# A two-layer decoder trunk: first weight chunk of each layer multiplied in f32, small loads reordered, layers written out

## The diff under test

- Chunk 0 is not split. x is copied from PSUM to `x_f32`, and TensorE multiplies the staged f32 weights with it, in two halves of four k each, the first as soon as its rows have landed. The other chunks keep their split.
- At the start only the identity and x are loaded ahead of chunk 0. The other constants follow chunk 1, the small parameters chunk 2, positions chunk 4, router bias and weights chunks 8 and 10. The rotary tables are computed later in layer 0.
- VectorE copies half of x, then splits `w_a`, and then splits x in one instruction. TensorE's order is q, a, k0, z0, z1, k1.
- The low halves of chunks 2, 3 and 4 are made earlier in VectorE's order.
- The hardware loop over the layers is replaced by code for each layer.

```diff
--- before.py
+++ after.py
@@ -436,7 +438,7 @@

         def low(dve, before, c):

-            dve.wait_ge(hi_done, before + (c + 1))
+            dve.wait_ge(hi_done, before // FRONT_CHUNKS * SPLIT + c)
             w = parts(c)
             nc.vector.scalar_tensor_tensor(out=w[:, 1, :, :], in0=staged(c), scalar=W_SCALE,
                                            in1=w[:, 0, :, :], op0=ALU.mult, op1=ALU.subtract).then_inc(split_done, 1)
@@ -467,39 +469,58 @@
                 eng.dma_start(lnp[:, i, :], w[bass.ds(layer, 1), :].partition_broadcast(P)
                               .rearrange("a o e -> a (o e)")).then_inc(signal, 16)

-        SETUP_LOADS = 2 + len(small_params(0))
+        SMALL = 16 * len(small_params(0))
+        SPLIT = FRONT_CHUNKS - 1

         @block.sync
         def _(sp):
             passes_reg = sp.alloc_register("sp_passes")
             sp.reg_mov(passes_reg, 0)
-            sp.dma_start(cst[:, :], constants).then_inc(tables_landed, 16)
-            sp.dma_start(cos[:, :].bitcast(I32), positions[0:1, :].partition_broadcast(P)
-                         .rearrange("a o e -> a (o e)")).then_inc(tables_landed, 16)
-
-            sp.dma_start(w_r[:, :, 0:E], w_router.rearrange("(k p) e -> p k e", p=P)).then_inc(tables_landed, 16)
-            sp.dma_start(x_nat[:, :, :], x[0, :, :].rearrange("(t p) d -> p t d", p=P)).then_inc(setup_landed, 16)
-            for dst, src in small_params(0):
-                sp.dma_start(dst, src).then_inc(setup_landed, 16)
-            sp.dma_start(b_r[:, :], b_router.rearrange("(o e) -> o e", o=1).partition_broadcast(P)
-                         .rearrange("a o e -> a (o e)")).then_inc(setup_landed, 16)
-            with sp.Fori(0, DEPTH) as layer:
-                before = sp.snap(layer * FRONT_CHUNKS)
+            sp.dma_start(cst[:, 0:P], constants[:, 0:P]).then_inc(ident_landed, 16)
+            for t in range(TT):
+                sp.dma_start(x_nat[:, t, :], x[0, t * P:(t + 1) * P, :]).then_inc(x_landed[t], 16)
+
+            def tables(step):
+
+                if step == 1:
+                    sp.dma_start(cst[:, P:CONST_W], constants[:, P:CONST_W]).then_inc(const_landed, 16)
+                elif step == 2:
+                    for dst, src in small_params(0):
+                        sp.dma_start(dst, src).then_inc(small_landed, 16)
+                elif step == 4:
+                    sp.dma_start(cos[:, :].bitcast(I32), positions[0:1, :].partition_broadcast(P)
+                                 .rearrange("a o e -> a (o e)")).then_inc(positions_landed, 16)
+                elif step == 8:
+                    sp.dma_start(b_r[:, :], b_router.rearrange("(o e) -> o e", o=1).partition_broadcast(P)
+                                 .rearrange("a o e -> a (o e)")).then_inc(router_landed, 16)
+                elif step == 10:
+                    sp.dma_start(w_r[:, :, 0:E], w_router.rearrange("(k p) e -> p k e", p=P)).then_inc(router_landed, 16)
+
+            for layer in range(DEPTH):
+                before = layer * FRONT_CHUNKS
                 passes = sp.snap(passes_reg)
                 for c, (w, col, width) in enumerate(front):

                     if c < STAGES:
                         sp.wait_ge(weights_used, place_left(passes, f"r{c}"))
                         apart(sp)
-                    sp.wait_ge(split_done, before + (c + 1))
-                    src = w[:, bass.ds(layer, 1), :, col:col + width].rearrange("p o k c -> p (o k) c")
-                    sp.dma_start(staged(c, width), src).then_inc(landed[c % STAGES], 16)
+                    elif c == STAGES:
+                        sp.wait_ge(chunk_done, before + (1 + STAGES))
+                    else:
+                        sp.wait_ge(split_done, layer * SPLIT + (c - STAGES))
+                    src = w[:, layer:layer + 1, :, col:col + width].rearrange("p o k c -> p (o k) c")
+                    if c == 0:
+                        sp.dma_start(staged(c)[:, 0:4, :], src[:, 0:4, :]).then_inc(first_rows, 16)
+                        sp.dma_start(staged(c)[:, 4:8, :], src[:, 4:8, :]).then_inc(landed[0], 16)
+                    else:
+                        sp.dma_start(staged(c, width), src).then_inc(landed[c % STAGES], 16)
+                    if layer == 0:
+                        tables(c)

                 def load_weights(c):

                     kind, j = PAIR_ORDER[c % PAIR_CHUNKS // 2]
-                    apart(sp)
-                    expert = sp.snap(layer * E + (c // PAIR_CHUNKS * 2 + j))
+                    expert = layer * E + (c // PAIR_CHUNKS * 2 + j)
                     src = expert_v[kind][:, bass.ds(expert, 1), c % 2, :].rearrange("p o c -> p (o c)")
                     if PLACE[c] == "late":
                         for half, dst in enumerate(late):
@@ -594,8 +602,8 @@
                     mm = pe.transpose(bank[:, b, i * P:(i + 1) * P], s, ident)
                 return mm

-            with pe.Fori(0, DEPTH) as layer:
-                before = pe.snap(layer * FRONT_CHUNKS)
+            for layer in range(DEPTH):
+                before = layer * FRONT_CHUNKS
@@ -604,7 +612,7 @@

                 def arrived(c):

-                    pe.wait_ge(split_done, before + (c + 1 + STAGES))
+                    pe.wait_ge(split_done, layer * SPLIT + c)
@@ -642,12 +650,13 @@

                 def x_transposed():
                     for t in range(TT):
-                        pe.wait_ge(x_ready, layer * TT + (t + 1))
+                        if layer == 0:
+                            pe.wait_ge(x_landed[t], 16)
+                        else:
+                            pe.wait_ge(x_ready, (layer - 1) * TT + (t + 1))
                         for c in range(2):
                             ended(f"xT{t}{c}", transposes(4 * c + t, [x_nat[:, t, k * P:(k + 1) * P]
                                                                       for k in range(4 * c, 4 * c + 4)]))
-
-                    pe.wait_ge(dve_done, D("xT11"))
@@ -666,24 +675,48 @@

                 x_transposed()

-                pe.wait_ge(dve_done, D("wa"))
+                def first_chunk():
+
+                    for half in range(2):
+                        if half == 0:
+                            pe.wait_ge(act_done, A("xT10"))
+                            pe.wait_ge(dve_done, D("xT11"))
+                            pe.wait_ge(first_rows, (layer + 1) * 16)
+                        else:
+                            pe.wait_ge(landed[0], layer * (FRONT_CHUNKS // STAGES * 16) + 16)
+                        for j in range(2):
+                            for i in range(2):
+                                m = (2 * j + i) * P
+                                for k in range(4 * half, 4 * half + 4):
+                                    mm = pe.matmul(bank[:, 4 + j, i * TOK:(i + 1) * TOK], staged(0)[:, k, m:m + P],
+                                                   x_f32[:, k, :], start=(k == 0 and i == 0),
+                                                   stop=(k == KT - 1 and i == 1))
+                            if half == 1:
+                                ended(f"q{j}", mm)
+
+                def decay_inputs(j):
+
+                    for i in range(2):
+                        h = 2 * j + i
+                        mm = pe.matmul(bank[:, j, i * TOK:(i + 1) * TOK], w_au[:, h * DK:(h + 1) * DK], aT,
+                                       start=True, stop=True)
+                    ended(f"z{j}", mm)
+
+                first_chunk()
+                pe.wait_ge(act_done, A("x_hi"))
+                pe.wait_ge(dve_done, D("x_lo"))
                 for k in range(KT):
                     for n, (wi, xi) in enumerate(PRODUCTS):
                         mm = pe.matmul(bank[0:RANK, 2, 0:TOK], w_a16[:, wi, k, :], xT[:, k, xi, :],
                                        start=(k == 0 and n == 0), stop=(k == KT - 1 and n == 2))
                 ended("a", mm)
+                arrived(1)
+                ended("k0", two_tiles(6, parts(1), 0, xT))
+                pe.wait_ge(small_landed, (layer + 1) * SMALL)
                 pe.wait_ge(act_done, A("aT"))
-                for j in range(2):
-                    for i in range(2):
-                        h = 2 * j + i
-                        mm = pe.matmul(bank[:, j, i * TOK:(i + 1) * TOK], w_au[:, h * DK:(h + 1) * DK], aT,
-                                       start=True, stop=True)
-                    ended(f"z{j}", mm)
-
-                for c in range(2):
-                    arrived(c)
-                    for j in range(2):
-                        ended(f"{'qk'[c]}{j}", two_tiles(4 + 2 * c + j, parts(c), j, xT))
+                decay_inputs(0)
+                decay_inputs(1)
+                ended("k1", two_tiles(7, parts(1), 1, xT))

                 for c in range(2, 4):
                     arrived(c)
@@ -983,18 +1020,19 @@
             passes_reg = act.alloc_register("act_passes")
             act.reg_mov(passes_reg, 0)

```

(148 more changed lines are left out.)

1 line of the change is left out of this document (removed), and 1 row of the table DVE_PLAN.

## What the kernel has to compute

```python
for i in range(DEPTH):                      # DEPTH = 2
    h = x @ w_in[i]
    q_g, k_g, v_g, r_g, a_g, q_d, k_d, v_d, gate_in = jnp.split(h, SPLIT_POINTS, axis=-1)
    log_a = jax.nn.log_sigmoid((a_g @ w_alpha_up[i]) + b_alpha[i]) / GLA_TAU
    o = gla_chunked(q_g, k_g, v_g, log_a)   # cumulative decay, chunks of 64
...
    y_gla = (o * silu(r_g)) @ w_gla_o[i]
    y_att = dilated_branch(q_d, k_d, v_d, positions) @ w_att_o[i]
...
    x = layer_norm(DN_ALPHA * x + mix, ln1_g[i], ln1_b[i])
    x = layer_norm(DN_ALPHA * x + grouped_moe(x, ...), ln2_g[i], ln2_b[i])   # 16 experts
```

## The kernel as it stood

| what | value |
|---|---|
| time, median of 3 runs | 1610.4 us (1609.38 to 1610.97) |
| the profiled execution | 1609.56 us, span 1607.8 us |
| TensorE busy, VectorE busy, ScalarE busy | 91%, 34%, 32% of the span |
| DMA moved | 512.52 MB, mean 319 GB/s, 425 to 428 GB/s in most of the expert part |
| first weight chunk issued | at 12.40 us |
| low half of a chunk on VectorE, high half on ScalarE | mean 4.42 us, 3.61 us |
| rotary tables on ScalarE: Sin, Abs, Sin; a table load | 0.51, 0.40, 0.51; 1.28 us |
| granted clock of TensorE, 20 to 24, 24 to 28.5, 28.5 to 51 us | 1.00, 0.55, 0.94 |
| the same, 805 to 811, 811 to 820, 820 to 822.5 us | 0.50, 0.52, 1.00 |

### One profiled run, no edit

The page is one execution under the profiler, slowest core; times in us unless marked ns, Lnnn a source line. Parts: engine busy times, 40 slices in busy tenths (PEclk is TensorE's granted clock), DMA queues, the critical chain, the costliest instruction groups (busy, mean ns, idle before and its releaser), DMA issues.

```text
span 1607.8 us, 22919 instructions
## 1 busy us (share of the span) xinstructions
PE 1468.8 (91%) x9278; PEld 812.0 (51%) x9278; DVE 551.0 (34%) x714; ACT 515.4 (32%) x608; POOL 2.3 (0%) x7
## 2 busy tenths in 40 slices
PE   5999998999999989889689999989999999898895
PEld 4678677853344323323266785877534343233331
DVE  5639756640111011011165486456401110111002
ACT  6558777430000000000074686773300000000000
POOL 0000000000000000000000000000000000000000
PEclk9999999999999999999979999999999999999998
DMA  9635643879999999999937256348699999999994
GB/s 306 220 106 175 222 159 120 329 283 383 427 428 425 428 428 427 428 427 428 395 109 261 72 202 221 136 184 315 255 421 427 428 426 428 427 428 427 428 427 185
DMA packets 88048, 512.52 MB, mean 319 GB/s; under 512 B 13136, under 2 KB 13264, under 8 KB 63104
## 3 DMA queue, kind: packets, MB, share of 16 engines
q1 hardware_dynamic: 87360, 508.88, 78.5%
q10 hardware_dynamic: 576, 2.10, 0.3%
HBM read 509.92 MB, written 1.05 MB: 318 GB/s over the span
## 4 chain that ended last, share of the span: by engine, by line
PE 66%; DMA 22%; issue 4%; DVE 4%; ACT 3%; SPq 1%; DVEq 0%; ACTq 0%
PE bank L927 27%; PE bank L623 18%; PE bank L639 9%; DMA ring<-in_w_e_gate 8%; DMA ring<-in_w_e_down 6%; DMA area<-in_w_e_gate 5%; PE bank L914 3%; PE bank L888 3%; DMA area<-in_w_e_up 3%; PE bank L594 2%; PE bank L822 1%; ACT ring L1006 1%; PE bank L792 1%; DVE ring L441 1%; ACT L1100 1%
## 5 line engine op out<-in xcount | busy, mean ns | idle before, releaser
L927 PE MATMUL bank<-ring,area 128*64 128x512 f32 x1952 | 432.8, 595 | 35.5 <-DMA ring<-in_w_e_down 15.1
L623 PE MATMUL bank<-xT,ring 128*128 128x256 f16 x2688 | 308.1, 277 | 17.1 <-ACT lnp L1100 7.7
L623 PEld LDWEIGHTS bank<-xT,ring 128*128 128x128 f16 x2688 | 264.4, 99 | 57.4 <-ACT lnp L1100 9.3
L927 PEld LDWEIGHTS bank<-ring,area 128*64 128x64 f32 x1952 | 137.3, 137 | 308.3 <-issue 251.6
L441 DVE SCALAR_TENSOR_TENSOR ring<-ring 128x4096 f16<-128x4096 f32 x48 | 212.3, 4423 | 90.6 <-ACT ring L1006 90.4
L927 PE MATMUL bank<-area 128*64 128x512 f32 x736 | 166.9, 600 | 17.5 <-DMA area<-in_w_e_up 7.2
L1626 DVE TENSOR_TENSOR area<-bank,area 128x512 f32<-128x512 f32 x32 | 22.1, 692 | 465.5 <-PE bank L927 465.5
L1006 ACT ACTIVATE ring<-ring 128x4096 f16<-128x4096 f32 x48 | 173.4, 3612 | 23.5 <-PE bank L623 19.7
L1612 DVE TENSOR_TENSOR x_nat<-x_nat,bank 128x512 f32<-128x512 f32 x64 | 41.4, 683 | 262.9 <-PE bank L914 262.9
L927 PEld LDWEIGHTS bank<-area 128*64 128x64 f32 x736 | 52.7, 138 | 122.3 <-issue 98.0
L1183 ACT ACTIVATE area<-bank 128x512 f32<-128x512 f32 x32 | 19.1, 597 | 274.7 <-PE bank L594 274.7
(11 more groups left out here) (183 smaller groups left out, 969.6 us busy)
## 6 DMA issues: line engine op xcount, KB each, us to landing
ring<-in_w_e_down SPq DMA_DIRECT2D x42, 2048.0 KB, 33.4
ring<-in_w_e_gate SPq DMA_DIRECT2D x40, 2048.0 KB, 34.1
ring<-in_w_e_up SPq DMA_DIRECT2D x40, 2048.0 KB, 33.0
ring<-in_w_in SPq DMA_DIRECT2D x38, 2048.0 KB, 7.9
area<-in_w_e_gate SPq DMA_DIRECT2D x18, 2048.0 KB, 31.8
area<-in_w_e_up SPq DMA_DIRECT2D x14, 2048.0 KB, 25.8
area<-in_w_e_down SPq DMA_DIRECT2D x14, 2048.0 KB, 35.9
spare<-in_w_e_up SPq DMA_DIRECT2D x10, 2048.0 KB, 37.8
```

The source lines that it names most:

```text
L623: mm = pe.matmul(bank[:, b, half * TOK:(half + 1) * TOK], w[:, wi, k, col:col + P], rhs[:, k, xi, :], start=(k == 0 and n == 0), stop=(k = ...
L927: mm = pe.matmul(bank[n * SLOTS:(n + 1) * SLOTS, b, :], lhs(k), weights(c, kk)[:, n * 512:(n + 1) * 512], start=(k == 0), stop=(k == KT - 1))
```

## A guess before measuring

It took each layer's start to be bound by a chain of loads, transposes and splits, not an engine. Savings of 1 to 8 us in layer 0, likeliest 2, and 2 in layer 1 gave 1606.2 us, range 1600.5 to 1611.5.

## Timing with the edit

About level: a run takes 0.26% less time than it did.

| | kernel before | changed kernel |
|---|---|---|
| time, median of 20 runs | 1610.95 us (1609.18 to 1612.53) | 1606.93 us (1604.57 to 1609.12) |
| the profiled execution | 1609.56 us, span 1607.8 | 1607.35 us, span 1605.5 |
| TensorE, VectorE, ScalarE busy | 91%, 34%, 32% | 92%, 34%, 32% |

The ratio is 0.9974, 95% interval 0.9968 to 0.998: 4.0 us or 0.26% faster, and the near end of the interval lies at 0.2%.

The account below looks back on a forecast made before the run.

Parts of the forecast that it names:

- Layer 0, the start: Start of layer 0: small loads at 26 us, then splits, k0, z, k1 to about 48, 2.7 us earlier.
- The step behind it: Start of layer 0: if the small loads land by 20 us, TensorE has no hole and 9 us are saved.
- The rotary tables: Layer 0, between r and the ks copies: 1.28 + 1.4 us on ScalarE, about 1 hidden, giving back 1.7 us.
- Layer 1: Start of layer 1: the 4.18 us wait for x's split goes, f32 products cost 15 us against 11.3; 1 to 3 saved.
- The shift is kept: Behind v: TensorE is busy throughout and experts go at the DMA's pace, so time gained earlier stays gained.
- The decay chain: Slower case: z comes 15 us later, low halves of chunks 3 and 4 late, two 3 us holes per layer, 1616 us.

## Review

### Why the prediction was right in its sum and wrong in its parts

I forecast 1606.2 us and it is 1606.93. That the sum came out so near is in part luck: the start of layer 0 gained 4.6 us and not 2, and the stages behind it, which I took as fixed, gave 2.85 us back in the trace. The part that by itself carries the whole gain, the layers written out, stands in the prediction as no term.

In what follows q, k, v and r name TensorE's products of the first weight chunks (q is chunk 0, k chunk 1, v chunks 2 and 3), a the products with the small weight `w_a`, z the decay inputs made from a, and o the output products of the GLA.

**The cause.** Writing the layers out is by itself worth the whole measured gain: in the old kernel with this alone the time is 1606.49 us, against 1606.93 for the full change and 1610.8 for the old kernel. In its trace the start of layer 1 is 2.8 us shorter (38.98 to 36.18 us from the first transposes to v), 2.24 of it because TensorE waits 1.94 and not 4.18 us for the split of x. At the end of layer 0 VectorE went back to the start of the loop and issued nothing for 3.19 us, while x waited to be split; with the code written out it starts 0.15 us after its layer norm. The Trainium skill, in "Runtime: NRT & Kernel Launch", section "Instruction fetch mechanics", says that a taken branch to code outside the current window forces a fetch before execution can go on. The idle 3.19 us at the loop's end and their absence without the loop agree, but no run here separated the fetch from the other work of the loop's return. A further 2.0 us of that trace are in the two expert stretches (449.72 to 448.53 and 455.21 to 454.39). All six kernels with written-out layers are below before there, by 0.55 to 1.19 us in layer 0 and 0.30 to 1.10 in layer 1; why was not tested.

**The rest of the change gains and gives back.** Against the kernel with only the layers written out, the changed kernel starts v in layer 0 4.8 us earlier (50.99 to 46.21). In the same two traces it loses 1.4 us in each layer on the o products, which ran at a mean granted clock of 0.85 instead of 1.00, 0.76 us at the start of layer 1, 0.31 and 0.65 us between v and o, and 0.38 and 0.52 us in the expert stretches. That is 5.5 us, of which the 2.85 of the o products may be different in another run, since the same products ran at either clock in kernels that differ only ahead of them. So the other parts together move the time by nothing that the medians show (1606.49 and 1606.93 us). They also depend on each other: with chunk 0 in f16 again and all else as changed, v in layer 0 started at 56.83 us and the kernel took 1618.76 us; with the old load order and all else as changed, v started at 48.37 and the kernel took 1609.56 us.

**Layer 0, the start: right mechanism, undersized.** I had v at about 48 us, 2.7 earlier, through VectorE's wait for the small loads, then the splits, k0, z and k1 (k in two halves, z between them). The wait ended at 26.55 us (I had 26), the hole of TensorE is there (5.61 us), and k0 started at 33.69 (I had 34). The rest took 12.5 us and not 14: the z products ran at the full clock, in 1.99 us, and v started at 46.21. The step behind it also holds: with the small loads directly behind chunk 0 VectorE waited until 13.87 us, v started at 40.70 and the kernel took 1601.33 us. "Small loads behind the first chunks" thus costs 5.6 us against the better place. The load of `w_a` took 16.4 us from issue to landing in the changed kernel and 9.6 us directly behind chunk 0, and the issue of the next small load held the queue for 8.62 and 5.02 us. The Trainium skill, "DMA: Bandwidth & Descriptors", section "Queues, rings and completion order", says that each DMA engine takes its descriptors in ring order; by that the small loads had to wait for what stood ahead of them, and the 16.4 and 9.6 us agree.

**The rotary tables: wrong by 1.6 us.** I charged 1.7 us for moving them ahead of the ks copies, ScalarE's copies behind r. The Sin needed no table load at that place, the copies started 1.25 us after it, and most of that lay beside other TensorE work: v to o grew by 0.11 us.

**Layer 1: right size, wrong account.** I said that the 4.18 us wait for the split of x goes and that f32 eats part of it, 1 to 3 us net; the stretch fell by 2.04. But I put the wait down to the chain that f32 cuts, although the row showed 3.19 us of VectorE in "issue". Writing the layers out removes that with f16 kept, and is 0.76 us better than the whole change. The f32 chunk is not dead weight in the new order: with chunk 0 in f16 again layer 1's stretch takes 38.48 us instead of 36.94, because the whole split of x stands in front. The f32 chunk itself took 16.23 us in layer 1, at a mean granted clock of 0.86, where I had 15; in layer 0, at the full clock, it took 14.05.

**"The shift is kept": wrong.** I took the stages behind v as fixed. In the trace the lower clock in the o products took 2.85 us back. The decay chain that I named as the way to a slower kernel did reach the path, with 0.47 us on the second v chunk of layer 1, not 3 us per hole.

**What stays open.** With eight filler products in the 1 us pause ahead of the o products the kernel took 1601.93 us, both o stretches were at the full clock, and one attention stretch was 2.75 us shorter. But kernels with the pause unfilled also had short o stretches: in the kernel before both took 8.45 us behind a pause of 1.05 us, and with chunk 0 in f16 again one took 9.92 us and the other 8.46 in the same trace, both behind 0.97 us. So what decides it is not shown.

### What to carry to other kernels

When one change bundles restructured code with reordered work, run the restructuring alone first: here it was worth the whole 4.0 us. Look twice at idle time that a trace puts down to "issue" just behind a loop's end: here the 3.19 us went with the loop, in a kernel where the chain that waited for them was left as it was. Put small loads that an in-order engine will wait for ahead of the bulk chunks that nobody needs yet (5.6 us here), and check whether a stage left untouched keeps its clock when it is moved in time.

### What the runs showed of the hardware

- The same 48 recorded f32 products took 8.45 us at a granted clock of 1.00 and 9.9 to 10.1 us at a mean of 0.83 to 0.85, behind TensorE pauses of about the same length (0.96 to 1.05 and 0.96 to 0.97 us). The Trainium skill, "TensorE: Matmul & The Clock Gate", Part 1, gives two levels, 1.2 and 2.4 GHz, with activity releasing the lower one; that a stretch's duration changes though its code does not agrees with it.
- A 128x128x256 product in f32 took 0.44 us at the full clock (32 in 14.05 us in layer 0), and the whole chunk 16.23 us in layer 1, where it began at the lower clock. The f16 triple of a chunk with the same work took about 11 us (22.46 us for two chunks).
- ScalarE's Sin behind Silu, in layer 0, needed no table load.
- The return of the hardware loop left VectorE 3.19 us in "issue" at the start of layer 1; with the layers written out its next instruction came 0.15 us after the one before.
